# Half chains of an output projection moved in between the last attention tiles

**Profile.** One profiled execution on the slowest core, in us unless ns is written; L12 is line 12 of the kernel. 1 busy time (PEld: TensorE's weight loads), 2 busy tenths in 40 slices (PEclk: granted clock), 3 DMA queues, 4 the chain that ended last, 5 costly groups with the idle time before them and its releaser, 6 DMA issues.

```text
span 1640.3 us, 28097 instructions; the slowest of 8 cores (1639.0 to 1640.3 us)
## 1 busy us (share of the span) xinstructions
PE 1577.1 (96%) x9666; PEld 817.3 (50%) x9666; DVE 935.6 (57%) x1928; ACT 545.3 (33%) x965; POOL 73.7 (4%) x144
## 2 busy tenths in 40 slices
PE   4899999999999999999899999999999999999998
PEld 2566554667666454444344444444444444444443
DVE  3545112456566775434566776776777678654444
ACT  2454134587878885343541111111111110000000
POOL 0000000000000000000000000000000000000000
PEclk9999999999999999999999999999999999999999
DMA  9984274541601699649227556555565555889884
GB/s 213 251 206 67 46 116 78 78 92 22 113 19 25 138 203 228 132 65 184 65 103 113 93 80 93 86 87 94 78 93 88 84 84 92 143 145 167 148 142 102
DMA packets 54504, 182.69 MB, mean 111 GB/s; under 512 B 7776, under 2 KB 23776, under 8 KB 40288
## 3 DMA queue, kind: packets, MB, share of 16 engines
q0 software_dynamic: 19056, 111.32, 45.0%
q1 hardware_dynamic: 35312, 69.58, 15.3%
HBM read 266.43 MB, written 16.91 MB: 173 GB/s over the span
## 4 chain that ended last, share of the span: by engine, by line
PE 88%; DVE 4%; DMA 3%; ACT 3%; issue 2%; SPq 0%; DVEq 0%; ACTq 0%; POOLq 0%
PE pair L1154 17%; PE bank L1154 13%; PE bank L1174 8%; PE pair L1174 8%; PE bank L975 6%; PE pair L916 6%; PE bank L916 6%; PE bank L1073 5%; PE pair L1043 4%; PE bank L1020 4%; PE bank L1138 2%; DMA arena<-xc 2%; PE pair L1098 2%; PE pair L1073 2%; PE bank L987 1%
## 5 line engine op out<-in xcount | busy, mean ns | idle before, releaser
L1154 PE MATMUL pair<-arena 128*128 128x512 bf16 x1280 | 289.3, 379 | 0.0
L1319 ACT ACTIVATE arena<-bank,arena 128x512 bf16<-128x512 f32 (+3 forms) x402 | 211.4, 585 | 50.8 <-PE bank L1022 24.8
L1154 PE MATMUL bank<-arena 128*128 128x512 bf16 x960 | 220.2, 379 | 0.0
L1154 PEld LDWEIGHTS pair<-arena 128*128 128x128 bf16 x1280 | 125.3, 98 | 151.0
L1680 DVE TENSOR_TENSOR arena<-arena 128x1024 bf16<-128x1024 bf16 (+2 forms) x216 | 127.8, 611 | 77.6 <-DMA arena<-wblk 38.6
L975 PE MATMUL bank<-arena 128*128 128x352 bf16 x768 | 155.3, 313 | 2.1 <-DVE arena L1520 2.1
L1154 PEld LDWEIGHTS bank<-arena 128*128 128x128 bf16 x960 | 93.9, 98 | 113.3
L1174 PE MATMUL bank<-arena 128*128 128x512 bf16 x616 | 138.2, 379 | 0.2 <-DVE arena L1665 0.2
L1174 PE MATMUL pair<-arena 128*128 128x512 bf16 x616 | 138.2, 379 | 0.0
L916 PE MATMUL bank<-arena 128*128 128x512 bf16 (+2 forms) x736 | 123.4, 322 | 1.5 <-DVE arena L1451 1.5
L1020 PE MATMUL bank<-arena 128*128 128x512 bf16 (+1 forms) x368 | 120.8, 337 | 1.9 <-ACT arena L1319 0.9
(11 more groups left out here) (205 smaller groups left out, 1714.1 us busy)
## 6 DMA issues: line engine op xcount, KB each, us to landing
arena<-wblk POOLq DMA_DIRECT2D x84, 1024.0 KB, 10.1
arena<-xc SPq DMA_DIRECT2D x16, 1024.0 KB, 14.7
arena<-wblk POOLq DMA_DIRECT2D x16, 768.0 KB, 9.0
arena<-wblk POOLq DMA_DIRECT2D x16, 640.0 KB, 8.6
arena<-arena SPq DMA_DIRECT2D x64, 135.0 KB, 5.8
arena<-xq SPq DMA_DIRECT2D x8, 1024.0 KB, 14.8
x<-arena SPq DMA_DIRECT2D x32, 256.0 KB, 4.2
arena<-x SPq DMA_DIRECT2D x32, 256.0 KB, 9.1
```

The costliest lines, as they stand in the source:

```text
L1154: ins = nc.tensor.matmul(bank[b], lhsT=lhs[:, q, :], rhs=rhs[:, q, :], start=(k in (0, 1, 3, 5) and q == 0), stop=(q == 7), skip_group_che ...
L1319: ins = act(out=self.Pt[z % NPTS][:, c:e], in_=bank[b][:, c:e], func=AF.Exp, bias=self.biasT[:, bc:bc + 1])
```

**Starting point.**

| what | value |
|---|---|
| time, median of 3 | 1643.42 us |
| time of the profiled execution | 1641.29 us |
| span of its slowest core | 1640.3 us (all cores 1639.0 to 1640.3) |
| granted TensorE clock | 0.996 on every core |
| TensorE busy | 1577.1 us (96%) |
| VectorE busy | 935.6 us (57%) |
| ScalarE busy | 545.3 us (33%) |
| chain that ended last | PE 88%, DVE 4%, DMA 3%, ACT 3%, issue 2% |

**Computes.**

```python
h = rms_norm(x, norm_mix)
z = h @ w_in                      # q, three kinds of k and v, gates, u
o_cmp = compressed_attention(...)     # 8 heads
o_slc = selected_attention(...)       # 16 chosen blocks of 64 keys
o_win = window_attention(...)         # 512 keys back
o_nsa = g0 * o_cmp + g1 * o_slc + g2 * o_win           # 1024 columns
o_conv = silu(layer_norm(depthwise_conv(glu(u), 31)))  # 1024 columns
x = x + concatenate([o_nsa, o_conv]) @ w_out           # the projection of this change
x = x + memory_cross_attention(rms_norm(x), rms_norm(mem))   # 4 heads, 256 memory tokens
x = x + (silu(h2 @ w_gate) * (h2 @ w_up)) @ w_down     # h2 = rms_norm(x)
```

**Modification.** Two new letters join the string. `q` is one matmul of a half chain: row tiles 4 to 7, the eight matmuls over the attention outputs, in bank 7. After the eighth, VectorE copies the bank to `part` in SBUF (two of the four buffers lie in the residual's tiles 13 and 14). `Q` adds the four halves to the residual in place. The 32 `q` stand two or three tiles apart among the last attention tiles, and from the first of them on the scores there go round banks 0, 1 and 6. Later the tiles 4 to 7 have only the eight matmuls over the convolution outputs. Weight blocks 22 to 25 are asked for in two pairs, further ahead; block 26 is asked for within the last convolution steps and waits for the third residual quarter, in place of the fourth. The fourth residual quarter is loaded only after the halves are added.

```diff
 MIX_ORDER, the pieces that differ:
-    "f3pf2SfSf7VSf6p ..."
-    "... pf5VSVSV4f3pf2S2V2f6pf3PH4R4VSVf5HpS2V2S4VSVSVSVSVSVSVSVSVSVSVS ..."
-    "... V3S3V6f8UH3Xpf4nfnf3pf6nf2pf3nf5pf7n2fpf7n2fpf2n2f6pfn2f7pR4Mb4nb4n ..."
-    "... nw8dw8dw8dw8dw8nw8ndw8nw8nd ..."
+    "f3pfR2fSfSf7VSf6p ..."
+    "... pf5VSVSV4f3pR2f2S2V2f6pf3PH4VSVf5HpS2V2S4qVSVSVSqVSVSqVSVSVSq ..."
+    "... V3qV2qV4f8UH3Xpf4nfnf3pf6nf2pf3nf5Rpf7n2fpf5Qf2n2fpf2n2f6pfn2f7pR3Mb4nb4n ..."
+    "... nw8dw8dw8dw8dnw8ndnw8ndnw8ndnw8nd ..."

-        self.free[20] = self.free[21] = ("conv", 15)
+        self.free[20], self.free[21] = ("conv", 11), ("conv", 15)

-        items = (0, 1, 7, 6) if FOUR_FROM <= self.n_s < FOUR_TO else (0, 1)
+        items = (0, 1, 6) if self.n_part and self.n_s < FOUR_TO else (0, 1, 7, 6) if FOUR_FROM <= self.n_s < FOUR_TO else (0, 1)

-                    self.next_block(("xr03", 0) if n_xres else None)
+                    self.next_block((f"xr0{min(self.ring - 24, 3)}", 0) if n_xres else None)

+                elif kind == "q":
+                    m, kc = 4 + self.n_part // 8, self.n_part % 8
+                    if kc == 0:
+                        self.wo_clr[m] = self.claim([7], "res", 0, "part", m)
+                    self.add("wo", 0, m, kc, 7, self.wo_clr[m])
+                    if kc == 7:
+                        self.add("part", m, 7)
+                    self.n_part += 1
+                elif kind == "Q":
+                    self.add("part_add")
                 elif kind == "w":
-                    m, kc = (n_w // 8, 8 + n_w % 8) if n_w < 32 else (4 + (n_w - 32) // 16, n_w % 16)
-                    if kc == 0:
+                    m, kc = (n_w // 8, 8 + n_w % 8) if n_w < 64 else (8 + (n_w - 64) // 16, n_w % 16)
+                    if kc == 0 or (kc == 8 and 4 <= m < 8):

+        self.part = self.rtt + [self.xr[0][:, m, :] for m in (13, 14)]

-                ins = nc.tensor.matmul(bank[b], lhsT=..., rhs=..., start=(kc == 0), stop=(kc == 15))
+                ins = nc.tensor.matmul(bank[b], lhsT=..., rhs=..., start=begins, stop=ends)

+            elif kind == "part":
+                m, b = u
+                DVE.wait_ge(S("wo"), "part", m)
+                if m == 4:
+                    DVE.wait_ge(S("acc1"), 7)
+                v.tensor_copy(out=self.part[m - 4], in_=bank[b]).then_inc(*S("res").tick(0, "part", m))
+            elif kind == "part_add":
+                DVE.wait_ge(S("xr01"), 0)
+                DVE.wait_ge(S("res"), 0, "part", 7)
+                for m in range(4, 8):
+                    dst = self.xr[0][:, m, :]
+                    ins = tt_(out=dst, in0=self.part[m - 4], in1=dst, op=ALU.add)
+                ins.then_inc(*S("res").tick(0, "parts"))
             elif kind == "res":
+                if h == 0 and 4 <= m < 8:
+                    DVE.wait_ge(S("res"), 0, "parts")

                 for q in range(4):     # the four loads of the residual
+                    if h == 0 and q == 3:
+                        SP.wait_ge(S("res"), 0, "parts")
```

More of the change, by code:

```diff
@@ L77 @@
     "SVf2VS2VfVf5Sfpf2SVfVSf6Sf3Sf2VTV2SV2Sf2pfSf4SVf2SVfSVf2SVf2SVfSVf2SVSVfVpf3Sf4SVfVfSf3Sf4Spf2VTV2SV2Sf3Sf4SVf2SVfSVf2SVf2SVpfSVf2SV2SVf3SVSf3Sf2VTf2S"
[L78 to L82, removed]
+    "f3pfR2fSfSf7VSf6pfVSf15pf4VSVSV4S2V2f6SfVSVf2SVf3SVpfPSV2f4Vf5S2f5SVfpf2SVSVf3SVf2SVf3SVSVf3S2V2f3pf3SVSVf4SVfSVf4SVSVf3SVSVfpf5Sf3SVfVSf3Sf4SpfSfVSV2"
+    "fVSVfSVf2SVfSVfSVfVf2Sf4SVfSVpf2Sf4Sf3TV2SVfSVfVSf3SVf2SVpfSVfSVfVf3Sf4SVfSVf2Sf3pfSf3TV2SVfSVfVSf3SVf2SVfSVfSVfVf2Spf4SVfSVf5Sf3Sf2VTV2SV2SfpH3f2Sf2S"
+    "VfSVfS2V3f2SVSHpf2SfVTf5HpSfSfVf4SfSfHpf4VSf4pf8pf5VSVSV4f3pR2f2S2V2f6pf3PH4VSVf5HpS2V2S4qVSVSVSqVSVSqVSVSVSqVSVSqVSVSVSqVSVSVSqVSVSqVSVS2VSqVSVSqVSVS"
+    "VSqVSVSVSqVSVSqVSVSVSqV2S2qVSVSVSqVSUVSVSqVSVqV2S3VSqVSVSqVSV2S2qVSVSVSqVSUVSqVSVSVqV2S3qVSVSVSqVSV2S2qVSVSqVSVSUVSqVSVSqV3S3qV2qV4f8UH3Xpf4nfnf3pf6nf"
+    "2pf3nf5Rpf7n2fpf5Qf2n2fpf2n2f6pfn2f7pR3Mb4nb4nb4nb4nb4nb4nb4nb4nw8dw8dw8dw8dnw8ndnw8ndnw8ndnw8ndw8nw8ndw8nw8ndXw8nw8ndw8nw8ndw8nw8ndw8nw8ndw16dw16d")
 MEM_ORDER = (
@@ L369, in fill_list @@
                 self.free[12 + 2 * j4 + w] = ("glu_a", (2 * j4 + 1) * 3 + 2)
-        self.free[20] = self.free[21] = ("conv", 15)
-        self.n_rows = self.n_step = self.n_post = self.n_side = 0
+        self.free[20], self.free[21] = ("conv", 11), ("conv", 15)
+        self.n_part = self.n_rows = self.n_step = self.n_post = self.n_side = 0
     def fill(self, n):
@@ L1062, in pe_program @@
                 i = 22 + cb if h == 0 or cb > 1 else 34 - cb
-                if kc == 0:
+                begins = kc == 0 or (kc == 8 and h == 0 and 4 <= m < 8)
+                ends = kc == 15 or (kc == 7 and h == 0 and 4 <= m < 8)
+                if begins:
                     ring(i)
@@ L1072, in pe_program @@
                     cat = self.catB
-                ins = nc.tensor.matmul(bank[b], lhsT=self.slot(i)[:, kc, m % 2 * 128:(m % 2 + 1) * 128], rhs=cat[:, kc % 8, h * 512:(h + 1) * 512], start=(kc == 0), stop=(kc == 15))
+                ins = nc.tensor.matmul(bank[b], lhsT=self.slot(i)[:, kc, m % 2 * 128:(m % 2 + 1) * 128], rhs=cat[:, kc % 8, h * 512:(h + 1) * 512], start=begins, stop=ends)
                 if kc == 15:
                     ins.then_inc(*S("wo").tick(h, m))
+                elif ends:
+                    ins.then_inc(*S("wo").tick("part", m))
             elif kind == "n_ssq":
```

**Effect.** Slower: a run takes 1.1% more time than it did.

The change made the kernel slower: 1663.69 us (median; lowest 1660.38) against 1643.69 us, a ratio of 1.0112 with a 95% interval of 1.0095 to 1.0129, or some 18 us.

A forecast was written before the change was run, and what follows sets the result against it. The prediction took TensorE to bound the kernel almost everywhere except the last attention tiles. Its terms, -6.9 + 2.5 + 2.7 + 1.3, summed to -0.4 us, giving 1643.0 us with a range of 1638.5 to 1648.0 us.

The forecast's parts named there:

- the full stretch: From 627 us on, TensorE full (32.96 of 33 us) with the output projection; moved matmuls were to take 6.9 us off it.
- The step on the attention tail: Last attention tiles: 5.28 us of TensorE idle, so growth of at least 1.6 us, estimated 2.5 us with three banks.
- The additions: Last convolution's work: four VectorE additions of 128x512 f32, 682 ns each, put 2.7 us on the path to the projection.
- their wait: Last convolution's work: VectorE's additions wait for the second residual quarter, estimated at 1.3 us.
- The way to the other side that the forecast named: VectorE stands some 6 us at the additions, TensorE behind it: about 1648 us; slower by over 0.2% had chance 0.30.
- The gain: Output projection: 32 matmuls leave TensorE's full stretch, sixteen taking 3.45 us, so 6.9 us leave the path.

**Why the prediction was wrong.**

The forecast was 1643.0 us, no change, from a sum of -6.9 us for the matmuls that leave the full stretch, +2.5 us for the attention tail, +2.7 us for the additions and +1.3 us for their wait. The kernel took some 18 us more, 1.0112 times its time before. By stages, on the slowest core of each profile, 11.4 us are lost ahead of the last selection, 6.8 us in the attention tail and 5.4 us in the last convolution steps, and 4.6 us are gained from the projection on.

**The main cause was in no term of the sum.** The forecast weighed the half chains and left the earlier weight requests without a price. Two weight blocks of 1 MB each now go out at the moment when the convolution's rows are loaded, on the same DMA engines, so TensorE waits 9.9 us for the rows where it waited for none, and the last selection comes 11.4 us later. This is shown from both sides: the earlier requests put alone into the old kernel cost a ratio of 1.0066 (some 11 us) with the same 9.9 us wait, and with those two blocks held back until the rows had landed the changed kernel had no such wait and its ratio went from 1.0112 to 1.0057. The old profile had the sign of it: from 541 to 551 us, the time of the later wait, the DMA engines were busy for a share of 0.78 with hardly anything but the rows. The Trainium skill's page "DMA: Bandwidth & Descriptors", section "Queues, rings and completion order", says that a queue is a row of rings, one on each of the same 16 DMA engines, and that each DMA engine goes round the queues that have work. The trace agrees as far as it shows: from 541 to 551 us GpSimd's queue moved 1.25 MB of weights and SyncE's 0.70 MB of rows, where SyncE's moved 1.77 MB before, and the row loads took 8.7 us to land in the median in place of 2.9.

**The step on the attention tail had the wrong size.** It took the 5.28 us of TensorE's idle time as room for 6.9 us of matmuls, which left 1.6 us, and put the whole growth at 2.5 us, so the lost score bank at 0.9. The tail grew by 6.8 us, about as much as the matmuls that were moved, and TensorE idled about as long as before (6.2 against 5.4 us). The half chains took one of the four banks in which scores run ahead of the exponentials, and without that lead ScalarE, almost full before, idled 5.7 of 51.1 us. With three score banks and no half chains the tail already grew by 4.2 us and the kernel's time by 0.35%; so the bank was the term that was far too small. The other 2.6 us came with the half chains, 1.9 us of TensorE's waits for the copies out of their bank among them, which the forecast had mostly hidden; their share was not run by itself.

**The additions were rightly placed, and their wait was too small.** The forecast had VectorE's four additions on the path (2.7 us; they took 2.50 us in the chain) and 1.3 us of waiting for the second residual quarter. The 14.8 us of landing that it went by are the median of eight loads, the four for the other 512 tokens among them, and the 1.3 us were not worked out from it. The wait was 3.1 us on the slowest core (0.4 to 4.0 us over the eight), TensorE waited 5.5 us behind it (0.9 before), and the stage grew by 5.4 us, to which comes 1.35 us for the first 16 matmuls of the projection at a lower clock (4.80 against 3.45 us). The way to the other side that the forecast named, VectorE standing at the additions with TensorE behind it, happened at about this size. Moving the additions behind the convolution's work, together with the gates of three weight blocks, took the ratio from 1.0112 to 1.0067, and the stage to 23.2 us, as short as before the change (23.6).

**The gain was rightly sized.** With the two blocks held back and the additions moved, what lies from the start of the projection on went from 1012.7 to 1005.1 us, 7.6 us against the 6.9 us of the forecast. It was given back in the tail: the ratio of that kernel is still 1.0016 (1.0006 to 1.0026). There the two weight blocks disturb the tail, but with the additions moved alone, where they do not, the tail is 7.1 us longer (51.4 against 44.3) and what follows from the projection on 6.8 us shorter (1005.9 against 1012.7).

**What to carry to other kernels.**

Asking for data sooner is a cost of its own: look at what else the DMA engines carry at the new moment and which engine waits for it, before anything is taken off the sum. Idle time of an engine that feeds a busier one is not simply free room: price the buffer that the new work takes, since the feeding engine may need it to stay ahead. And an addition with a wait for a load, put into the order of an engine that others hang on, stops all that stands behind it, so it belongs just ahead of its first reader.

**What the runs showed of the hardware.**

Two requests of 1 MB were enough to make the median of twenty-four loads of 135 KB take three times as long to land (8.7 against 2.9 us), and the DMA engines moved about as much in that time as without them: from 541 to 551 us 196 GB/s in the changed kernel and 180 GB/s in the old one.

A wait costs more than its length: with TensorE's wait of 9.9 us the granted clock fell to 0.50 from 545 to 550 us and was still 0.52 from 550 to 555 us, with TensorE at work again, and behind the waits of 5.5 us in all it was 0.62 from 650 to 655 us, where 16 matmuls took 4.80 us instead of 3.45. The Trainium skill's page "TensorE: Matmul & The Clock Gate", section "Loop structure matters more than you think", shows a loop in which TensorE waits for a DMA ahead of each matmul and then runs it at the lower clock; the granted clock here agrees, for a single wait.
